# Narrower pitch of the two normalized-activation buffers and other filler sizes in the SBUF layout of a three-block transformer kernel

**Trace summary.** The page is one execution under the profiler, slowest core; times in us unless marked ns, Lnnn a source line. Parts: engine busy times, 40 slices in busy tenths (PEclk is TensorE's granted clock), DMA queues, the critical chain, the costliest instruction groups (busy, mean ns, idle before and its releaser), DMA issues.

```text
span 1093.3 us, 20978 instructions
## 1 busy us (share of the span) xinstructions
PE 1048.6 (96%) x8608; PEld 993.7 (91%) x8608; DVE 837.0 (77%) x1433; ACT 630.7 (58%) x1059; POOL 65.5 (6%) x79
## 2 busy tenths in 40 slices
PE   8999899999989989999999997999999989999996
PEld 7876899999988888999999897899989989999996
DVE  6466999888798878988788789998965597755452
ACT  7545686666567856766665693222333367976440
POOL 1222100000002001000001000000000021000010
PEclk9999999999999999999999999999999999999999
DMA  9358366566667854767776542222435275566651
GB/s 357 117 188 312 126 223 193 193 181 192 196 213 230 283 200 160 264 216 254 249 218 200 186 159 92 64 90 90 144 93 163 61 264 176 194 192 193 194 171 39
DMA packets 59424, 200.41 MB, mean 183 GB/s; under 512 B 6720, under 2 KB 10432, under 8 KB 59200
## 3 DMA queue, kind: packets, MB, share of 16 engines
q1 hardware_dynamic: 57600, 194.54, 54.7%
q10 hardware_dynamic: 1728, 4.53, 1.2%
HBM read 197.99 MB, written 1.05 MB: 182 GB/s over the span
## 4 chain that ended last, share of the span: by engine, by line
PE 79%; DVE 12%; ACT 5%; DMA 2%; issue 1%; ACTq 0%; POOL 0%; SPq 0%; DVEq 0%
PE ps L480 78%; DVE wlo L1575 4%; ACT L1050 1%; ACT whi L1050 1%; DVE rst L1608 1%; ACT hh L1050 1%; DMA ring<-pa_w_out 1%; DVE x L1575 1%; DVE hl L1581 1%; DVE w L1575 1%; DMA ring<-rg_w_out 1%; DMA ring<-pa_w_in 0%; DMA ring<-w_o 0%; DVE raw L1575 0%; DVE bks L1575 0%
## 5 line engine op out<-in xcount | busy, mean ns | idle before, releaser
L480 PE MATMUL ps<-hh,whi 128*128 128x256 f32 (+1 forms) x1656 | 473.6, 286 | 6.2 <-DVE wlo L1575 3.2
L480 PE MATMUL ps<-hl,whi 128*128 128x256 f32 (+1 forms) x1656 | 462.9, 280 | 0.0
L480 PE MATMUL ps<-hh,wlo 128*128 128x256 f32 (+1 forms) x1656 | 462.8, 279 | 0.0
L1575 DVE TENSOR_TENSOR wlo<-ring,whi 128x1024 fp32r<-128x1024 f32 (+2 forms) x314 | 376.2, 1214 | 54.5 <-ACT whi L1050 53.9
L1050 ACT ACTIVATE whi<-ring 128x1024 fp32r<-128x1024 f32 (+2 forms) x314 | 322.4, 1038 | 65.5 <-PE ps L480 44.8
L480 PEld LDWEIGHTS ps<-hh,whi 128*128 128x128 f32 x1656 | 314.9, 190 | 27.4 <-issue 15.6
L480 PEld LDWEIGHTS ps<-hl,whi 128*128 128x128 f32 x1656 | 315.1, 190 | 1.3 <-issue 1.0
L480 PEld LDWEIGHTS ps<-hh,wlo 128*128 128x128 f32 x1656 | 315.2, 190 | 0.0
L480 PE MATMUL ps<-hidh,whi 128*128 128x256 f32 x608 | 168.1, 276 | 0.0
L480 PE MATMUL ps<-hidh,wlo 128*128 128x256 f32 x608 | 167.9, 276 | 0.0
L480 PE MATMUL ps<-hidl,whi 128*128 128x256 f32 x608 | 167.9, 276 | 0.0
(11 more groups left out here) (364 smaller groups left out, 1325.7 us busy)
## 6 DMA issues: line engine op xcount, KB each, us to landing
ring<-ffn_w_in SPq DMA_DIRECT2D x88, 512.0 KB, 3.5
ring<-ffn_w SPq DMA_DIRECT2D x64, 512.0 KB, 4.6
ring<-w_in SPq DMA_DIRECT2D x51, 512.0 KB, 3.4
ring<-ada_w SPq DMA_DIRECT2D x48, 512.0 KB, 4.1
ring<-ffn_w_out SPq DMA_DIRECT2D x32, 448.0 KB, 3.4
ring<-rg_w_in SPq DMA_DIRECT2D x20, 512.0 KB, 4.6
ring<-ffn_w_out SPq DMA_DIRECT2D x16, 512.0 KB, 3.6
ring<-pa_w_in SPq DMA_DIRECT2D x15, 512.0 KB, 6.8
```

Of the source, the lines that this page charges most:

```text
L480: return e.matmul(o, l, r, start=start, stop=stop)
L1575: return e.tensor_tensor(o, a, b, op)
```

**Starting point.**

| what | before |
|---|---|
| median of 3 runs | 1093.87 us (1093.38 to 1095.12) |
| profiled execution, its own time | 1095.12 us |
| span of the profile | 1093.3 us |
| TensorE matmul busy | 1048.6 us (96%), 8,608 matmuls |
| VectorE busy | 837.0 us (77%) |
| ScalarE busy | 630.7 us (58%) |
| GpSimd busy | 65.5 us (6%) |
| mean granted clock of TensorE | 0.987 |
| DMA | 200.41 MB, mean 183 GB/s |

**Task.**

```python
def first_block(x, ...):                       # DEPTH = 2
    for l in range(DEPTH):
        h = rms_norm(x, norm_mix[l])
        if l % 2 == 0:
            x = x + pool_attn_mixer(h, ...)    # pooling and 8-head attention, out 1024x1024
        else:
            x = x + rglru_mixer(h, ...)        # in 1024x2560, scan over time, out 1280x1024
        h = rms_norm(x, norm_ffn[l])
        x = x + conv_ffn(h, ...)               # in 1024x5632, gelu(g)*u, out 2816x1024
    return x

def second_block(x, c, ...):                   # DEPTH_2 = 1
    sh1, sc1, gt1, sh2, sc2, gt2 = split(silu(c) @ ada_w + ada_b)
    h = rms_norm_2(x, norm_mix_g) * (1 + sc1) + sh1
    p = h @ w_in                               # 1024 x 6400, of it 4096 columns of gates
    y_a, y_b, y_c, y_d = rwkv7(p), spatial_gating(p), short_conv(p), s5(p)
    merged = sum of sigmoid(gate) * y
    x = x + gt1 * (merged @ w_o)
    h = rms_norm_2(x, norm_ffn_g) * (1 + sc2) + sh2
    x = x + gt2 * (relu(h @ ffn_w1) ** 2 @ ffn_w2)   # 1024 x 4096 x 1024
    return rms_norm_2(x, final_g)
```

**Patch.**

`hh` and `hl` get a pitch of 320 instead of 384 elements for each of their eight rows of 128 channels (256 are used, 258 in the last two stages with a shift). That frees 2,048 bytes of each partition for either. Six fillers get other sizes: the one ahead of the weight buffers, and those ahead of the hidden buffers of the two feed-forward parts of the first block, of `yh`, of `mgh` and of `hid2h`. Nothing else is different: no instruction, no size of an operand, no order and no semaphore.

```diff
-        hh = alloc(ctx, "hh", [128, 8, T + 128], F32R)
-        hl = alloc(ctx, "hl", [128, 8, T + 128], F32R)
+        hh = alloc(ctx, "hh", [128, 8, T + 64], F32R)
+        hl = alloc(ctx, "hl", [128, 8, T + 64], F32R)
         rw4 = alloc(ctx, "raw", [128, 4, T])
         raw = [rw4[:, i, :] for i in range(4)]
-        alloc(ctx, "fill", [128, 80])
+        alloc(ctx, "fill", [128, 56])
         whi = [alloc(ctx, f"whi{i}", [128, 8, 128], F32R) for i in range(NS)]
@@ (feed-forward of layer 0)
-        alloc(st, "fill", [128, 112])
+        alloc(st, "fill", [128, 8])
         hidh = [alloc(st, "hidh", [128, 22, T], F32R)] * 2
@@ (rglru)
-        alloc(st, "fill", [128, 112])
+        alloc(st, "fill", [128, 56])
         yh = alloc(st, "yh", [128, 10, T], F32R)
@@ (feed-forward of layer 1)
-        alloc(st, "fill", [128, 112])
+        alloc(st, "fill", [128, 16])
         hidh[1] = alloc(st, "hidh", [128, 22, T], F32R)
@@ (mixers of the second block)
-        alloc(s2, "fill", [128, 88])
+        alloc(s2, "fill", [128, 16])
         mgh = alloc(s2, "mgh", [128, 8, T], F32R)
@@ (last feed-forward)
-        alloc(st, "fill", [128, 112])
+        alloc(st, "fill", [128, 48])
         hid2h = alloc(st, "hidh2", [128, 32, T], F32R)
```

**Outcome.** Run time went up by 1.5%.

The changed kernel takes 1110.58 us (1108.04 to 1111.19), the kernel before 1093.86 us (1093.38 to 1095.12): a ratio of 1.0154, 95% interval 1.0131 to 1.0179, about 17 us slower. The kernel before itself spreads more than its first runs showed: over the 32 executions beside the experiments it took 1090.17 to 1103.30 us, with medians of 1096.68 and 1095.33 us, so against these the loss is 14 to 15 us. Six further executions of the changed kernel took 1107.17 to 1114.52 us, so none of them came down into that range. Ratios compare fast executions alone; one more execution of the changed kernel, at 2107.58 us, was slow and stands in none of these numbers.

The account below looks back on a forecast made before the run. The prediction took TensorE to bound the kernel, with no work removed or added and its pace unchanged; side gains of about 0.5 us took 1093.87 us to 1093.4 us, range 1086 to 1099 us.

Parts of the forecast that it names:

- TensorE bounds the kernel.: Whole kernel: TensorE makes 79% of the chain of waits that ended last, VectorE 12%, ScalarE 5%, DMA 2%.
- No instruction is added; only the pace of an access can change the time.: Whole kernel: only buffer starts move, so only accesses running at another pace can act; removed work 0, added 0.
- The small gains hoped for there: VectorE's tile work about 1 us at the end if 1% saved, DMA under 1 us; side gains entered as about 0.5 us.
- TensorE's pace stays, since 256 columns take as long for rows of the input as for rows of the hidden part.: All matmuls: pace unchanged by new starts, as input and hidden rows go alike; within 0.2% given 0.42.
- If reads of rows and weights hinder each other by 1 ns in each of 8,608 matmuls, the time is 8.6 us longer.: TensorE's operand reads: six remainders instead of one could hinder, giving 1102.5 us; slower by over 0.2% given 0.24.
- The first feed-forward part goes at 117.8 ns a matmul in the kernel before, because of waits.: First feed-forward part, 1,061 matmuls in 125 us: extra 4.8 ns each, about 5 us, goes with operand waits and fuller VectorE.

**Why the prediction was wrong.**

The forecast was 1093.4 us, no change, in a range of 1086 to 1099 us. It took 1110.58 us. Below, the distance is the number of bytes from the start of the weight block to the start of the streamed row within a partition, and "192 by 256" means that it leaves 192 when divided by 256.

- *TensorE bounds the kernel.* This held. Its share of the chain that ended last was 79% and became 81%, and a step of its pace went straight into the time.
- *No instruction is added; only the pace of an access can change the time.* This held as well. VectorE's low part of a weight tile took 1,232 ns before and after, ScalarE's high part 1,052 and 1,051 ns, and the weight transfers stayed 2% of the chain. The small gains hoped for there, about 0.5 us, were not seen in these durations.
- *TensorE's pace stays, since 256 columns take as long for rows of the input as for rows of the hidden part.* This is the step that failed. The step took the pace as unchanged and put the term for it at nothing. The two kinds of rows stood in different buffers, but at one and the same distance to the weights in the old layout: 192 by 256. They could not tell whether placement matters, because this part of it had not been varied. In the changed layout only `pah` and `hid2h` kept that distance; the other float32r rows (`hh`, `hidh`, `yh`, `mgh`) left it (`hid2h` missed the pace of 113.3 ns, called the quick pace below, in that profile all the same), and the pace of an unbroken row of matmuls went from 113.3 to 116.7 and 117.8 ns.
- *If reads of rows and weights hinder each other by 1 ns in each of 8,608 matmuls, the time is 8.6 us longer.* This rival named what came true, that TensorE's pace changes with where its operands start, and was sized too small; that the reads hinder each other is its reason, and no run shows it. The step measured is 3.3 to 4.5 ns; the 17 us lost are 1.9 ns for each of the 8,608, as not every matmul is in an unbroken row. Of the places where three matmuls of 256 columns follow one another without a break, 85% went at 113.3 ns each in the profile of before and 3% in that of the changed kernel; 82% of some 6,800 places times 3.3 to 4.5 ns are an estimate of 18 to 25 us, and the spans differ by 19.5 us. The rival also said that all streamed rows started at one remainder before and at six after. That holds by 512 bytes and for the float32r rows; by 1,024 it is seven, and `yin` stood apart.
- *The first feed-forward part goes at 117.8 ns a matmul in the kernel before, because of waits.* The reading was right, and the figure only looks like the slow pace. It is an average over 2.8 us of idle time and a granted clock of 0.50 from 125.5 to 128.9 us; the unbroken places of that stage went at 113.3 ns.

The main cause of the measured loss is that most streamed rows left the distance of 192 by 256 to the weights, so that unbroken matmuls went at 116.7 to 117.8 ns instead of 113.3. The largest part of it comes from the filler ahead of the weight buffers, which moved them by 96 bytes against `hh` and `hl`. With this filler alone changed, the kernel took 1109.79 us, a ratio of 1.0124 (1.0072 to 1.0176) beside 1.0154 (1.0131 to 1.0179) for the whole change; in its trace the first feed-forward part started 851 matmuls in 100 us (884 before), while the second product, whose rows had moved along with the weights, still started 443 in 50 us (444 before). Its stages that read `hh` account for 12.0 of the 15.4 us by which its profiled span is longer than the one before. The smaller pitch of `hh` and `hl` is innocent: alone it gave a ratio of 0.9991 (0.9960 to 1.0022), since it moves the rows by multiples of 256 bytes. The six fillers without the pitch gave 1.0142 (1.0094 to 1.0190). What the other five fillers add is not settled: in the trace of the changed kernel the stages that read `hidh`, `yh`, `mgh` and `hid2h` are longer than before by 11.7 us together, and by about 3 us with the one filler, yet the two medians differ by only 0.8 us and the intervals overlap.

It is the distance between the two operands that counts, not the place of either alone. With the one filler, `hh` stood where it always had and lost the quick pace, and the hidden rows kept it with the weights in their new place. With everything from `hh` on moved by 416 bytes, so that the weights stood where the change puts them, by 512, the ratio was 0.9970 (0.9940 to 1.0000). With all rows at a distance of 448 instead of 192 bytes by 512 it was 1.0020 (0.9991 to 1.0049), so the period is 256. Distances of 0, 32, 128, 160 and 224 by 256 showed the pace of 113.3 ns at no place of any stage in the profiles taken, 128 being seen in one stage only; 64 was seen in three stages and showed it in one, for some 60 matmuls; 96 was not tried.

A rival was that the paces are drawn by chance and the changed kernel had bad luck. There is chance in it, but within the good distance: with the pitch alone the first feed-forward part ran at 117.8 ns (427 matmuls in 50 us for `hidh`) and the last at 113.3 ns (532 in 60 us), at equally good distances. Four profiles of layouts with the good distance throughout had 85, 61, 57 and 38% of their places at 113.3 ns, and spans of 1093.3, 1098.3, 1100.2 and 1106.7 us. This fits the spread of the kernel before, 1090.17 to 1103.30 us, but only one of its executions was profiled, so that this is the cause is not shown. Chance does not explain the loss: the layouts that left the distance in most stages (the change, its six fillers, its one filler) never dropped below 1106.32 us, and of all executions at the good distance one alone, 1108.52 us with everything moved by 416 bytes, was as slow as that. And with the one filler it was the stages of `hh`, those that had left the distance, that had no place at 113.3 ns.

Open: what decides after a break whether a stage gets the quick pace at a good distance; why `mgh` had it at only 13% of its places with the one filler, and at none with the pitch alone; and whether the partner is the high or the low part of the weights, since both moved together in every run. That the two reads of TensorE itself, of the streamed row and of the next weight block, meet somewhere is what the distance suggests, but no run shows it directly; other buffers between them moved with the weights too.

**What to carry to other kernels.**

When a kernel is bound by an unbroken row of matmuls, treat the starts of streamed rows and weight blocks in SBUF as one layout, since any allocation put between them, a filler or a real buffer, can change their distance. Here 96 bytes less between them cost 3 to 4% of the pace, and the worst distance tried, 0 by 256, cost 6% (120.0 against 113.3 ns). Count the matmuls in a window in which TensorE is busy all the time, and compare that number, not the duration of one matmul, before and after a change of layout. And if stages of the old trace all run at the same pace, check whether they differ at all in what the change varies before concluding that it has no effect.

**What the runs showed of the hardware.**

- A row of float32r matmuls of 256 columns with a weight block each, at a granted clock of 1.00, goes at 113.3 ns a matmul or slower: steadily at 116.7 or 117.8 ns, at 120.0 ns at a distance of 0, and in some stages at a mixture with a mean of 117.3 to 118.8 ns. In the last product of the changed kernel, 768 matmuls, every three steps take 353 or 354 ns, once 355. The Trainium skill, "TensorE: Matmul & The Clock Gate", section "Wait — 56ns, not 53.3ns?", gives about N ÷ 2.4 GHz + 2.5 ns from start to start for back-to-back matmuls once warm; for 256 columns that is an estimate of 109.2 ns. No stretch here comes down to it, and the measured 113.3 ns decides for this kernel.
- The quick pace of 113.3 ns was found over whole stages only at a distance of 192 by 256 bytes from weight block to streamed row (448 and 192 by 512 alike), and 32 bytes to either side lost it (160: 117.3 ns; 224: 118.3 ns).
- At the good distance two paces are possible, and one is held over whole stages: 113.3 ns for 768 matmuls of one stage, 117.8 ns for 528 of another in one execution. The Trainium skill, "SBUF — State Buffer", section "SBUF: two separate sides", holds that on the engine side only the port pair shared by GpSimd and VectorE makes engines wait. The traces agree as far as VectorE and ScalarE go, whose tiles took 1,232 and 1,051 ns in both layouts; what was lost was lost on TensorE, and went with the distance between two operands of its own. Whether one of its reads waits for the other, no run here shows.
